# The first up slab of each layer computed by token tile, its low parts made by GpSimd

**Profile.** The page is one execution under the profiler, slowest core; times in us unless marked ns, Lnnn a source line. Parts: engine busy times, 40 slices in busy tenths (PEclk is TensorE's granted clock), DMA queues, the critical chain, the costliest instruction groups (busy, mean ns, idle before and its releaser), DMA issues.

```text
span 1376.0 us, 19017 instructions
## 1 busy us (share of the span) xinstructions
PE 1302.6 (95%) x7913; PEld 1075.3 (78%) x7913; DVE 950.1 (69%) x1221; ACT 499.4 (36%) x769; POOL 151.1 (11%) x168
## 2 busy tenths in 40 slices
PE   5999999999988999999998999999999999899996
PEld 2798656447955469889887898986988998789895
DVE  4867767658677765877788666666577778754546
ACT  3322146123355043443333434324344333343432
POOL 2201100100000110013321000001001232000000
PEclk9999999999999999999999999999999999999998
DMA  9643540426510675577765677536557684455551
GB/s 356 240 150 105 198 131 1 153 71 205 199 62 1 213 265 171 180 258 248 295 231 177 232 244 247 191 125 255 181 179 255 249 309 164 153 184 184 183 185 60
DMA packets 104911, 257.77 MB, mean 187 GB/s; under 512 B 8213, under 2 KB 11766, under 8 KB 104570
## 3 DMA queue, kind: packets, MB, share of 16 engines
q1 hardware_dynamic: 80432, 171.75, 36.8%
q0 software_dynamic: 20192, 75.58, 15.1%
q10 hardware_dynamic: 4202, 9.23, 1.9%
HBM read 255.49 MB, written 1.05 MB: 186 GB/s over the span
## 4 chain that ended last, share of the span: by engine, by line
PE 76%; DVE 12%; ACT 4%; DMA 3%; issue 3%; POOL 1%; POOLq 0%; SPq 0%; DVEq 0%; ACTq 0%
PE bank L767 74%; DVE weights_low L2144 2%; PE bank L928 2%; DMA weight_ring<-in_w_in_dram 2%; DMA start_ring<-in_w_mod_dram 1%; ACT odd_prob L1758 1%; DVE negated_maxima L2387 1%; ACT weights_high L1568 1%; ACT even_A L1702 1%; DVE statistics L2098 1%; DVE even_A L2083 1%; DVE x L2097 1%; DVE xn L2091 1%; DVE x L2618 1%; POOL inverse_roots L666 1%
## 5 line engine op out<-in xcount | busy, mean ns | idle before, releaser
L2144 DVE TENSOR_TENSOR weights_low<-weight_ring,weights_high 128x2048 fp32r<-128x2048 f32 (+1 forms) x124 | 272.5, 2200 | 224.8 <-ACT weights_high L1568 224.7
L1568 ACT ACTIVATE weights_high<-weight_ring 128x2048 fp32r<-128x2048 f32 (+1 forms) x124 | 227.5, 1837 | 391.5 <-PE bank L767 328.8
L767 PE MATMUL bank<-uT_high,weights_high 128*128 128x256 f32 (+1 forms) x1200 | 341.2, 284 | 6.5 <-issue 2.7
L767 PE MATMUL bank<-uT_low,weights_high 128*128 128x256 f32 (+1 forms) x1200 | 339.5, 283 | 0.0
L767 PE MATMUL bank<-uT_high,weights_low 128*128 128x256 f32 (+1 forms) x1200 | 339.4, 283 | 0.0
L767 PEld LDWEIGHTS bank<-uT_high,weights_high 128*128 128x128 f32 (+1 forms) x1200 | 228.3, 190 | 11.8 <-ACT gate_tanh L1899 6.7
L767 PEld LDWEIGHTS bank<-uT_low,weights_high 128*128 128x128 f32 (+1 forms) x1200 | 228.4, 190 | 1.0
L767 PEld LDWEIGHTS bank<-uT_high,weights_low 128*128 128x128 f32 (+1 forms) x1200 | 228.4, 190 | 0.5
L1986 DVE SCALAR_TENSOR_TENSOR modulation_sums<-modulation_ring,silu_c_columns,modulation_sums 128x1024 f32<-128x1024 f32 x112 | 148.7, 1328 | 15.4 <-DMA modulation_ring<-in_w_ada_dram 7.8
L767 PE MATMUL bank<-weights_high,hidden_high 128*128 128x512 f32 x256 | 101.7, 397 | 1.1 <-DVE weights_low L2144 1.1
L767 PE MATMUL bank<-weights_low,hidden_high 128*128 128x512 f32 x256 | 101.2, 395 | 0.0
(11 more groups left out here) (311 smaller groups left out, 2166.0 us busy)
## 6 DMA issues: line engine op xcount, KB each, us to landing
weight_ring<-in_w_in_dram SPq DMA_DIRECT2D x52, 1024.0 KB, 6.7
modulation_ring<-in_w_ada_dram POOLq DMA_DIRECT2D x48, 1024.0 KB, 6.9
weight_ring<-in_w_up_dram SPq DMA_DIRECT2D x32, 1024.0 KB, 5.4
weight_ring<-in_w_down_dram SPq DMA_DIRECT2D x32, 1024.0 KB, 5.0
modulation_ring<-in_w_mod_dram POOLq DMA_DIRECT2D x16, 1024.0 KB, 5.4
weight_ring<-in_o_w_in_dram SPq DMA_DIRECT2D x10, 1024.0 KB, 5.3
weight_ring<-in_w_branch_dram SPq DMA_DIRECT2D x16, 512.0 KB, 3.7
weight_ring<-in_w_o_dram SPq DMA_DIRECT2D x8, 1024.0 KB, 7.0
```

What stands on the lines that cost most here:

```text
L767: return track(pe.matmul(*args, **kw))
L1568: act.activation(ring[:, s, c0:kn * cols], wring[:, slot, c0:kn * cols], ACT.Copy).then_inc(S["high_ready"], 1)
L2144: dve.tensor_tensor(lo[:, s, c0:kn * cols], wring[:, slot, c0:kn * cols], hi[:, s, c0:kn * cols].bitcast(F32), ALU.subtract).then_inc(w_fr ...
```

**Starting point.**

| | value |
|---|---|
| measured, median of 3 | 1382.53 us |
| the profiled execution's own time; its span | 1377.82 us; 1376.0 us |
| PE, PEld, DVE, ACT, POOL busy | 95%, 78%, 69%, 36%, 11% |
| chain that ended last | PE 76%, DVE 12%, ACT 4%, DMA 3%, issue 3%, POOL 1% |
| granted TensorE clock, 690 to 711, 711 to 735 and 735 to 760 us | 1.00, 0.96, 0.97 of full speed |
| 1165 to 1182 us: PE busy, DVE busy | 12.21 us, 15.55 us of 17.00 |

**Computes.**

```python
D_MODEL, SEQ, DEPTH, D_FF = 1024, 256, 2, 4096
ALPHA = (2 * DEPTH) ** 0.25

def layer_norm(x):
    mu = jnp.mean(x, axis=-1, keepdims=True)
    var = jnp.mean(jnp.square(x - mu), axis=-1, keepdims=True)
    return (x - mu) * lax.rsqrt(var + LN_EPS)

# one layer, from its mixed branches on (g1, sh2, sc2, g2: rows of silu(c) @ w_ada + b_ada)
x = layer_norm(ALPHA * x + g1 * (mixed @ w_o)) * ln1_g + ln1_b
u = layer_norm(x) * (1 + sc2) + sh2
h = jnp.square(jax.nn.relu(u @ w_up + b_up))          # 1024 -> 4096
x = layer_norm(ALPHA * x + g2 * (h @ w_down)) * ln2_g + ln2_b
```

**Change tried.** Slab up0 leaves the weight ring. Its two halves are fetched straight behind the output slabs o0, into memory that no longer holds live data, once the last attention product has been read. ScalarE writes both high parts after that of o0; GpSimd writes both low parts (two subtractions of 128x2048) behind its last gate sums and ahead of its inverse roots. TensorE transposes, multiplies and returns up0 one token tile at a time, tokens stationary and 512 weight columns moving, then transposes the result. VectorE handles the first half of o's tile 0 ahead of o1's second low part, no longer makes low parts for up0, and interleaves the two tiles' norms and splits. The modulation sums of the MLP's second stage are moved by one step, and the sums of parts 1 and 2 use banks of their own; two groups of filler products are dropped and one shortened.

```diff
...
                + [s for j in range(8) for s in halves(f"gate{j}") + [(f"branch{j}", 0)]]
-               + halves("o0", "o1", "up0") + [s for j in range(1, 8) for s in halves(f"up{j}", f"down{j - 1}")]
+               + halves("o0", "o1") + [s for j in range(1, 8) for s in halves(f"up{j}", f"down{j - 1}")]
                + halves("down7"))
-assert len(LAYER_SLABS) % WSLOTS == 0
...
     jobs += [(("o", h, t), lo) for h in range(2) for t in range(TC)]
-    jobs += mod_jobs(LAYER_MODS, 1, lo) + mod_jobs(LAYER_MODS, 2, lo)
-    jobs += [(("x2T", i), hi) for i in range(4)] + mod_jobs(LAYER_MODS, 3, lo)
+    jobs += mod_jobs(LAYER_MODS, 1, (4,)) + mod_jobs(LAYER_MODS, 2, (5,))
+    jobs += [(("x2T", t, b), (4 + 2 * t + b,)) for t in range(TC) for b in range(2)] + mod_jobs(LAYER_MODS, 3, lo)
+    jobs += [(("upt", t), (4 + t,)) for t in range(TC)]
     for j in range(9):
...
         pooled = sb("pooledT", [P, 2, N], where=hyb)
+        fright = sb("forget_of_keys", [P, FH, N], F32R, where=hyb)
+        fleft = sb("forget_of_queries", [P, N], F32R, where=hyb)
+        late_raw = ExitStack()
+        _, up_raw1 = (sb(f"late_raw_{i}", [P, WCOLS], where=late_raw) for i in range(2))
+        late_raw.close()
+        late = ExitStack()
+        late_high = sb("late_weights_high", [P, WCOLS], F32R, where=late)
+        late_low = sb("late_weights_low", [P, WCOLS], F32R, where=late)
+        late.close()
         qT = sb("qT", [P, 4, N], where=hyb)
...
         vr = sb("v", [P, TC, 8, HD], where=hyb)
-        fright = sb("forget_of_keys", [P, FH, N], F32R, where=hyb)
-        fleft = sb("forget_of_queries", [P, N], F32R, where=hyb)
         prob = sb("prob", [P, 2, 3 * P], where=hyb)
...
+        mlp_raw = ExitStack()
+        _, up_raw0 = (sb(f"hidden_raw_{i}", [P, WCOLS], where=mlp_raw) for i in range(2))
+        mlp_raw.close()
+        up_raw = [up_raw0[:, :], up_raw1[:, :]]
         mlp = ExitStack()
...
         hyb.close()
+        up_parts = [[v[:, :, :, :].rearrange("p b k n -> p (b k n)") for v in (hhigh, hlow)],
+                    [v[:, :] for v in (late_high, late_low)]]
...
                 for name, h in LAYER_SLABS:
+                    if (name, h) == ("o1", 0):
+                        b, n = sec.bank(("PV", 3), 1)
+                        sp.wait_ge(free[b], n)
+                        for part in range(2):
+                            sp.dma_start(up_raw[part].rearrange("p (k n) -> p k n", k=4),
+                                         w_slab("up0", part, l)[0]).then_inc(late_in[part], 16)
                     load(sec, name, h)
...
                         mod_chunks(sec, 3, 2, 3)
+                for h in range(2):
+                    hi, lo = up_parts[h]
+                    pool.wait_ge(S["late_high"], sec.at("late_high", h + 1))
+                    pool.tensor_tensor(lo, up_raw[h], hi.bitcast(F32), ALU.subtract).then_inc(S["late_low"], 1)
                 if sec.last:
-                    tile_roots(1, range(4))
+                    tile_roots(1)
                     inverse_root(5, 0)
...
                     mod_chunks(sec, 4, 0, 1)
-                    tile_roots(1, range(4))
+                    tile_roots(1)
                     mod_start(sec, 4)
...
             def slab(name, h):
+                if name == "up0":
+                    pe.wait_ge(S["late_low"], sec.at("late_low", h + 1))
+                    return [v.rearrange("p (k n) -> p k n", k=4) for v in up_parts[h]]
                 slot, before = sec.slab((name, h))
...
-                def turn_xn(name, n0, between):
-                    outs = [start((name, i)) for i in range(4)]
-                    for tt in range(TC):
-                        pe.wait_ge(S["xn_ready"], sec.at("xn_ready", n0 + tt + 1))
-                        for i, o in enumerate(outs):
-                            for j in range(2):
-                                ins = turn(o[:, N * j + P * tt:N * j + P * tt + P],
-                                           xn[:, tt, P * (2 * i + j):P * (2 * i + j) + P], P)
-                            if tt == TC - 1:
-                                done(ins, (name, i))
-                        if tt == 0:
-                            between()
-                def turn_tile(tt):
-                    pe.wait_ge(S["xn_ready"], sec.at("xn_ready", tt + 1))
+                def turn_tile(tt, name="xT", n0=0):
+                    pe.wait_ge(S["xn_ready"], sec.at("xn_ready", n0 + tt + 1))
                     for b in range(2):
-                        o = start(("xT", tt, b))
+                        o = start((name, tt, b))
                         for n in range(4):
                             ins = turn(o[:, P * n:P * n + P], xn[:, tt, P * (4 * b + n):P * (4 * b + n) + P], P)
-                        done(ins, ("xT", tt, b))
+                        done(ins, (name, tt, b))
...
                 reduce_part(1)
-                keep_busy(start(("x2T", 0)), 3)
                 reduce_part(2)
-                keep_busy(start(("x2T", 0)), 3)
-                turn_xn("x2T", TC, between=lambda: reduce_part(3))
-                keep_busy(start(("up", 0, 0)), 4)
+                keep_busy(start(("x2T", 0, 0)), 2)
+                turn_tile(0, "x2T", TC)
+                reduce_part(3)
+                def up_of_tile(o, tt, ks):
+                    for k in ks:
+                        if k % 4 == 0:
+                            pe.wait_ge(S["u_ready"], sec.at("u_ready", 8 + 2 * tt + k // 4 + 1))
+                        ins = multiply(o[:, :], ui(k, tt), cut(slab("up0", k // 4), k % 4, 0, COLS),
+                                       start=(k == 0), stop=(k == KD - 1))
+                    if KD - 1 in ks:
+                        done(ins, ("upt", tt))
+                def turn_up(outs, tt):
+                    copied(("upt", tt))
+                    for i, o in enumerate(outs):
+                        for m in range(2):
+                            ins = turn(o[:, N * m + P * tt:N * m + P * tt + P],
+                                       tanhg[:, tt, P * (2 * i + m):P * (2 * i + m) + P], P)
+                        if tt == TC - 1:
+                            done(ins, ("up", 0, i))
+                o = start(("upt", 0))
+                up_of_tile(o, 0, range(6))
+                turn_tile(1, "x2T", TC)
+                up_of_tile(o, 0, range(6, KD))
+                o = start(("upt", 1))
+                up_of_tile(o, 1, range(4))
+                firsts_up = [start(("up", 0, i)) for i in range(2)]
+                turn_up(firsts_up, 0)
+                up_of_tile(o, 1, range(4, KD))
+                def finish_first(k):
+                    if k == 3:
+                        turn_up(firsts_up, 1)
                 for j in range(9):
-                    if j < 8:
+                    if 1 <= j < 8:
                         features_out(both(f"up{j}"), [("up", j, 0), ("up", j, 1)], u, N, 2,
-                                     wait=u_split(2) if j == 0 else lambda k: None)
+                                     wait=finish_first if j == 1 else lambda k: None)
                     if j == 8 and not sec.last:
...
                 order.section(sec)
-                for tt in range(TC):
+                def modulate_tile(name, tt, cols):
                     for b in range(2):
-                        o = ready(("xT", tt, b))
+                        o = ready((name, tt, b))
                         for n in range(4):
...
                             ins = act.activation(whole[:, k, P * tt:P * tt + P], o[:, P * n:P * n + P], ACT.Identity,
-                                                 bias=mcol[:, 0, k:k + 1], scale=mcol[:, 1, k:k + 1])
-                        release(ins, ("xT", tt, b))
+                                                 bias=cols[:, 0, k:k + 1], scale=cols[:, 1, k:k + 1])
+                        release(ins, (name, tt, b))
+                for tt in range(TC):
+                    modulate_tile("xT", tt, mcol)
                     if tt == 0:
...
                 load_norm(l, 1)
-                def modulate_u(name, cols):
-                    for i in range(4):
-                        o = ready((name, i))
-                        for j in range(2):
-                            k = 2 * i + j
-                            ins = act.activation(whole[:, k, :], o[:, N * j:N * j + N], ACT.Identity,
-                                                 bias=cols[:, 0, k:k + 1], scale=cols[:, 1, k:k + 1])
-                        release(ins, (name, i))
...
                         release(ins, ("gate", j, i))
+                def high_late(h):
+                    act.wait_ge(late_in[h], l * 16 + 16)
+                    act.activation(up_parts[h][0], up_raw[h], ACT.Copy).then_inc(S["late_high"], 1)
...
                         high_part("o0", 1)
+                        for h in range(2):
+                            high_late(h)
                     if g < 4:
...
```

(71 more changed lines are left out.)

**After the run.** The kernel now needs 0.77% more time.

The changed kernel takes 1390.24 us (median of five runs, 1389.35 to 1391.72), the kernel before on the same chip 1380.65 us (1378.92 to 1384.83). The ratio is 1.0077, with a 95% interval of 1.0062 to 1.0092: slower by 0.6% to 0.9%, some 10 us. The profiled spans are 1388.1 and 1376.0 us.

What follows compares the result with a forecast made beforehand. The prediction took TensorE's products to bound the kernel almost everywhere, but VectorE's chain after o1 where the change acts. Its terms summed as 1382.5 - 10 + 12 = 1384.5 us, range 1370 to 1398 us.

Steps and rivals of the forecast that it cites:

- The new form ends up0, the first slab of the MLP, about 5 us earlier per layer, 10 us in all.: VectorE's chain after o1: work and waiting taken off it let up0 end about 5 us earlier per layer, 10 in all.
- A cast of VectorE is shut out until GpSimd's instruction ends.: VectorE's cast beside GpSimd's gate sum: it took 1.52 us, against 0.42 alone, and seems shut out until that sum ends.
- Only the last quarter's cast falls into a subtraction, and TensorE loses 6 us per layer.: Last quarter of o0's input: its cast waits for the first subtraction, holding TensorE up 6 us per layer, 12 in all.
- A subtraction takes 7.2 us, by the 1.80 us of a gate sum of 512 columns.: GpSimd's two subtractions per layer: 2048 columns take about 7.2 us each, as a sum over 512 columns takes 1.80.
- If the waiting cast is not let in between the two subtractions, 7 us more per layer.: Strongest way to slower, at o0's input: the cast waits for both subtractions, another 7 us per layer, giving 1398 us.
- Gain and loss cancel: 1384.5 us, within 1370 to 1398, no change the likeliest case.: Whole kernel: 10 us gained, 12 lost, 1384.5 us; chances 0.29 faster, 0.38 within 0.5%, 0.33 slower.

**Why the prediction was right about the mechanism and short on its price.**

The main cause of the slower time is that GpSimd's two 128x2048 subtractions, put right behind the last gate sum, shut VectorE out while it splits the input of the output projection's first slab, o0, into high and low parts. Each held one VectorE instruction until it was done (4.88 us for a low part that takes 0.69, 4.75 us for a cast that takes 0.43), and TensorE waited for both. This cost 20.6 us in the two layers; the form by token tile gave 10.4 us. Added to the kernel before by themselves, two such subtractions per layer made it 14.2 us slower (1393.03 us against 1378.86). With them left out of the changed kernel, and zeros from ScalarE in place of the low parts, it was 8.9 us faster than before (1369.96 us). Cut into eight pieces each, at the same place, they left 1378.03 us against 1379.70; the interval of that ratio, 0.9970 to 1.0006, includes no change.

- *The new form ends up0, the first slab of the MLP, about 5 us earlier per layer, 10 us in all.* Right in sum. From o0's end to VectorE's square of the MLP's next hidden slab the changed kernel needs 6.5 us less in the first layer and 4.0 us less in the second; without the subtractions it is 6.9 and 3.4 us. That the first layer gains more goes with the clock: in the kernel before, the granted clock was 0.87 from 733 to 746 us, where up0 starts in the first layer, and 1.00 in the second (1182 to 1194 us); the changed kernel needs 51.5 us in both, the one before 58.0 and 55.4. The estimate had no such term.
- *A cast of VectorE is shut out until GpSimd's instruction ends.* Right. Held instructions ended 0.29 us (cast) and 0.55 us (low part) behind the subtraction that held them. The Trainium skill, "SBUF — State Buffer", § "Who interferes with whom", says that the two engines share a pair of memory ports, that an instruction which issues first has it until it ends while the other is blocked, and that VectorE's casts can need it, as do its operations with two SBUF inputs beside a GpSimd instruction that reads SBUF. The trace agrees: 4.88 and 4.75 us for instructions of 0.69 and 0.43 us. When the subtractions were held back until the splits were done, an operation with one input in PSUM took 0.68 us beside the second of them, the usual time of that operation.
- *Only the last quarter's cast falls into a subtraction, and TensorE loses 6 us per layer.* This is the step that failed. The low part of the quarter before, with two inputs from SBUF, was caught by the first subtraction, and the cast by the second. The last split ended 8.5 us later in each layer (18.1 us from the first cast to its end, 9.6 before). On top, behind its waits of 4.8 and 2.4 us TensorE was granted a clock of 0.66 from 1165 to 1170 us in the second layer and of 0.60 from 712 to 720 us in the first, against 1.00 there before, and the stretch from the last split to o0's end grew by 1.2 and 2.3 us. Where the waits were short, with the subtractions in eight pieces, the clock stayed at 1.00 in these stretches. Two rows of the kernel before warned of the low parts:

```profile
1143.11 3.01 DVE L2144 TENSOR_TENSOR weights_low<-weight_ring,weights_high 128x2048 fp32r<-128x2048 f32 x1
...
1147.59 0.69 DVE L2456 TENSOR_TENSOR uT_low<-mergedT,uT_high 128x512 fp32r<-128x512 f32 x1
```

The first, a weight slab's low part beside the gate sums, took 3.01 us and not 2.29, so an operation with two SBUF inputs waits too; the second starts 0.3 us after the last gate sum, where the first subtraction would be running.

- *A subtraction takes 7.2 us, by the 1.80 us of a gate sum of 512 columns.* Mis-sized: the two took 4.69 and 4.97 us. The mean of 1.80 us held waits for VectorE (the 24 sums took 1.28 to 3.35 us, their median is 1.37), and scaling it by four scaled the waits; even the shortest, times four, is 5.1 us, so the time doesn't grow in full proportion to the columns. The Trainium skill, "GPSIMD Engine Reference", § "Elementwise — side-by-side cycle accounting", has 4497 ns for a two-input float32 sum of 2048 elements; the trace's 4.69 us is near it. This error hid the other, and that was luck: with 4.69 us the one held cast would have cost under 4 us per layer, and the forecast would have been 1380 us.
- *If the waiting cast is not let in between the two subtractions, 7 us more per layer.* This did not happen: VectorE was let in between them. The loss came from two instructions being held, one after the other.
- *Gain and loss cancel: 1384.5 us, within 1370 to 1398, no change the likeliest case.* The time, 1390.24 us, lies in the range; it is slower by 0.77%, and the likeliest case was not the one that came. The gain was sized well (10 against 10.4 us), the loss too low (12 against 20.6 us). The sum with measured terms is 1380.65 - 10.4 + 20.6 = 1390.9 us.

**What to carry to other kernels.**

An idle GpSimd is no free place for work on SBUF: here each of its long subtractions held up a cast or a two-input operation of VectorE until it ended, wherever it was put, so look at what VectorE issues in that time, and whether a chain runs through it. Where the work must be there, cut it into short instructions; eight pieces took back nearly all of the collision's cost (18.6 of 20.6 us ahead of o0's end) but lost 4.5 us behind it, while they ran (for 17.8 us in place of 9.6). And price a GpSimd operation by a row that stood alone: a mean from a stretch where VectorE was busy includes the waits (1.80 us, where the shortest of the same sums took 1.28).

**What the runs showed that was not expected.**

- The waiting takes in the low parts too, not casts alone: float32 operations of VectorE with both inputs in SBUF waited (0.69 us became 4.88 and 4.36 us, 2.29 us became 6.40), while one with an input in PSUM (0.68 us) and the batch statistics (0.69 us while GpSimd worked in pieces) did not.
- Between two GpSimd instructions that follow each other without a gap, the waiting VectorE instruction is served: beside the subtraction in eight pieces, which took 1.17 us each with the waits in them, VectorE's splits took 0.95 to 1.12 us.
- GpSimd's subtraction of 128x2048 took 4.61 to 4.97 us with two different inputs (6.63 us where VectorE was let in) and 3.66 to 3.93 us with one tile as both inputs. Of 256 columns, an eighth, the shortest took 0.73 us.
- Two waits of TensorE, of 4.8 and 2.4 us with six products between them, were followed by the clock's lower level for most of the next 5 us (0.66 granted, second layer); the 19 products there took 6.22 us, and 4.62 us in the kernel with the pieces, where the clock stayed at 1.00.
